# One round of weight splitting moved on ScalarE and one on VectorE in the expert loop of a hybrid layer

**Trace summary.** How to read it: one execution, slowest core, us unless ns; L and a number is a source line. 1 busy time by engine, 2 the same in 40 slices (tenths; PEclk the granted TensorE clock), 3 DMA queues, 4 the chain that set the end, 5 groups by cost and what they waited for, 6 DMA issues and landing times.

```text
span 2637.2 us, 31800 instructions
## 1 busy us (share of the span) xinstructions
PE 2437.3 (92%) x11397; PEld 1827.5 (69%) x11397; DVE 1456.7 (55%) x1576; ACT 1215.7 (46%) x1376; POOL 180.9 (7%) x181
## 2 busy tenths in 40 slices
PE   6999999899997999999998389999999999999990
PEld 6888688667886889996787366666666666666650
DVE  4322476654324234444223477777777777777764
ACT  4222333353223224333222167767666677676751
POOL 0000000000000000000000101111111111111102
PEclk9999999999998999999999689999999999999995
DMA  5333133103222224650322579999999999999985
GB/s 177 100 95 95 44 100 96 56 25 120 98 99 106 95 95 138 183 182 16 109 95 88 179 276 400 406 394 400 399 393 401 391 409 400 401 397 406 401 324 213
DMA packets 141957, 580.33 MB, mean 220 GB/s; under 512 B 24394, under 2 KB 26704, under 8 KB 86736
## 3 DMA queue, kind: packets, MB, share of 16 engines
q1 hardware_dynamic: 136528, 562.85, 57.2%
q0 software_dynamic: 5376, 16.81, 2.0%
HBM read 571.15 MB, written 25.23 MB: 226 GB/s over the span
## 4 chain that ended last, share of the span: by engine, by line
PE 67%; DMA 11%; DVE 11%; issue 5%; ACT 4%; POOL 0%; DVEq 0%; ACTq 0%; SPq 0%; POOLq 0%
PE psd L720 42%; DVE e_lo L1861 5%; PE psd L1061 5%; DMA e_raw<-in_w_down_dram 5%; DMA e_raw<-in_w_gate_dram 4%; PE psx L1033 3%; PE psx L1034 3%; ACT y_sb L1444 2%; PE psx L1018 2%; PE psx L1041 2%; PE psd L1067 1%; PE psd L1069 1%; PE psd L1068 1%; PE psd L968 1%; DMA e_raw<-in_w_up_dram 1%
## 5 line engine op out<-in xcount | busy, mean ns | idle before, releaser
L1861 DVE TENSOR_TENSOR e_lo<-e_raw,e_hi 128x2048 fp32r<-128x2048 f32 x320 | 721.3, 2287 | 142.4 <-ACT e_hi L1400 140.9
L1400 ACT ACTIVATE e_hi<-e_raw 128x2048 fp32r<-128x2048 f32 x320 | 602.9, 1913 | 120.3 <-DMA e_raw<-in_w_gate_dram 68.2
L1505 DVE TENSOR_TENSOR w_lo<-w_raw,w_hi 128x1024 fp32r<-128x1024 f32 (+1 forms) x240 | 290.9, 1213 | 656.6 <-ACT w_hi L1114 656.5
L1114 ACT ACTIVATE w_hi<-w_raw 128x1024 fp32r<-128x1024 f32 (+1 forms) x240 | 252.0, 1050 | 775.3 <-PE psd L720 775.3
L1033 PE MATMUL psx<-e_hi,xt_pair 128*128 128x512 f32 x1024 | 418.9, 409 | 14.0 <-DVE e_lo L1861 7.2
L1034 PE MATMUL psx<-e_lo,xt_pair 128*128 128x512 f32 x1024 | 407.5, 398 | 0.0
L720 PE MATMUL psd<-w_hi,act_hi 128*128 128x512 f32 (+1 forms) x832 | 320.0, 385 | 6.3 <-DVE act_lo L1566 2.3
L720 PE MATMUL psd<-w_hi,act_lo 128*128 128x512 f32 (+1 forms) x832 | 319.2, 384 | 0.0
L720 PE MATMUL psd<-w_lo,act_hi 128*128 128x512 f32 (+1 forms) x832 | 319.2, 384 | 0.0
L1033 PEld LDWEIGHTS psx<-e_hi,xt_pair 128*128 128x128 f32 x1024 | 196.7, 192 | 88.3 <-DVE e_lo L1861 39.5
L1061 PE MATMUL psd<-e_raw,he 128*64 128x512 f32 x512 | 233.2, 598 | 2.3 <-ACT y_sb L1444 2.3
(11 more groups left out here) (302 smaller groups left out, 2949.6 us busy)
## 6 DMA issues: line engine op xcount, KB each, us to landing
e_raw<-in_w_gate_dram SPq DMA_DIRECT2D x128, 1024.0 KB, 13.1
e_raw<-in_w_up_dram SPq DMA_DIRECT2D x128, 1024.0 KB, 8.1
e_raw<-in_w_down_dram SPq DMA_DIRECT2D x128, 1024.0 KB, 11.2
w_raw<-in_w_in_dram SPq DMA_DIRECT2D x72, 512.0 KB, 3.5
w_raw<-in_w_ckv_dram SPq DMA_DIRECT2D x64, 512.0 KB, 3.7
w_raw<-in_w_out_dram SPq DMA_DIRECT2D x32, 512.0 KB, 3.6
w_raw<-in_w_cq_dram SPq DMA_DIRECT2D x32, 512.0 KB, 3.6
w_raw<-in_w_co_dram SPq DMA_DIRECT2D x32, 512.0 KB, 3.6
```

Of the source, the lines that this page charges most:

```text
L1114: act.activation(w_hi[j % 2][:, :, 0:w], w_raw[j % 4][:, :, 0:w], ACT.Copy).then_inc(hi_done, 1)
L1400: act.activation(e_hi[n][:, :], raw_at(b, r)[:, :], ACT.Copy).then_inc(e_hi_done, 1)
L1505: dve.tensor_tensor(w_lo[j % 2][:, :, 0:w], w_raw[j % 4][:, :, 0:w], w_hi[j % 2][:, :, 0:w].bitcast(F32), ALU.subtract).then_inc(lo_done, 1)
L1861: dve.tensor_tensor(e_lo[n][:, :], raw_at(b, r)[:, :], e_hi[n][:, :].bitcast(F32), ALU.subtract).then_inc(e_lo_done, 1)
```

**Timings so far.**

| | us |
|---|---|
| median of 3 runs | 2644.48 |
| the runs | 2639.09, 2644.48, 2645.4 |
| the profiled execution (fastest of them) | 2639.09 |
| its span | 2637.2 |
| TensorE busy in it | 2437.3 (92%) |
| VectorE busy | 1456.7 (55%) |
| ScalarE busy | 1215.7 (46%) |
| VectorE, `e_lo` (L1861), 320 times | 721.3 |
| ScalarE, `e_hi` (L1400), 320 times | 602.9 |

**Reference program.**

```python
def expert_block(args):
    tok, e = args
    xb = x_pad[tok]
    a = jax.nn.silu(xb @ w_gate[e]) * (xb @ w_up[e])   # 2048 x 512 each
    return a @ w_down[e]                               # 512 x 2048
y_rows = lax.map(expert_block, (row_tok.reshape(nblk, MOE_BLOCK), blk_expert))
y_rows = y_rows.reshape(n_rows, D) * row_w[:, None].astype(y_rows.dtype)
y = jax.ops.segment_sum(y_rows, row_tok, num_segments=N + 1)[:N]
```

**Modification.** The order of two pieces of work is changed, and nothing of the work itself. On ScalarE `e_hi` 3 of expert b + 1 no longer stands at the end of pass b, ahead of the y rows, but at the start of pass b + 1, in its `gate_up`. On VectorE `gate_times_up` stands ahead of `e_lo` 0 of expert b + 1 rather than behind it.

```diff
             def gate_up(b, more=False):
-                for r in range(3 if more or isinstance(b, int) and b == 0 else 4, 6):
+                for r in range(3, 6):
                     e_split(b, r, more)
...
                 if ahead:
-                    for r in range(4):
+                    for r in range(3):
                         e_split(b + 1, r)
                 if behind:
                     y_rows_out(b - 1)
...
                 if behind:
                     e_split(b - 1, 11)
-                if ahead:
-                    e_split(b + 1, 0)
                 gate_times_up(b)
                 if ahead:
-                    for r in (1, 2):
+                    for r in range(3):
                         e_split(b + 1, r)
                 split_he(b)
```

**Outcome.** The edit cost 1.6% of the run time.

| | before | after |
|---|---|---|
| median, us | 2644.40 (4 runs, 2639.09 to 2645.4) | 2683.48 (4 runs, 2681.93 to 2689.16) |
| profiled execution, us | 2639.09 | 2689.75 |
| its span | 2637.2 | 2687.9 |
| time up to expert 0's transposes | 1518.4 | 1527.6 |
| 29 passes, from the transposes in pass 1 to those in pass 30 | 948.49 | 987.82 |

The changed kernel takes 1.0155 of the time (95% interval 1.0136 to 1.0176), 39 us more by the medians. The profiled executions stand 50.7 us apart. 9.2 of that lie ahead of the experts, where both kernels hold the same instructions in the same order, 39.3 in the loop and the rest behind it.

A forecast was written before the change was run, and what follows sets the result against it. The prediction took the chain from last down matmul to round 5 as the bound: 29 x 1.40 = 40.6, less 7.7 = 33 us, about 1 for the last expert, together +34, median 2678. Its range was 2668 to 2690.

The forecast's parts named there:

- The chain: Last down matmul to round 5: `e_hi` 3 behind `he_pair` delays `e_lo` 3 to 5 by 1.40 us each pass.
- One sign: VectorE in the expert loop: its wait for `e_hi` was to grow by 1.4 us a pass.
- hidden by DMA: Rival for the expert loop: DMA sets the pass and hides the change, time 2644 to 2650; chance 11%.
- faster: Rival at y rows and `he_pair`: no longer behind late weights, worth 7.7 us, time 2637; chance 6%.
- What comes back: Passes with late weights: y rows and `he_pair` go ahead of `e_hi` 3, so 7.7 us of lateness go away.
- The sum: Whole kernel: 29 x 1.40 = 40.6, less 7.7 = 33 us in the loop; with the last expert, +34 us.
- the stated range: Whole kernel: 2668 to 2690, for price 1.2 to 1.7, clock in three passes fewer or more, median spread 3 us.
- Ten or more: Rival ahead of round 3: gap lowers TensorE's clock in ten passes more, +16, 2694; slower by more 13% in all.
- VectorE at 0: VectorE's `he` ahead of `e_lo` 0: delay covered by 2.0 us ahead of round 2, 0.9 at `he_pair`; cost 0.
- The paragraph on queues: SP's loads: issued some 2 us or 1.4 us later, still in time; DMA's 32.71 us a pass stays below 33.57.
- What bounds the kernel: Expert loop: a closed chain through y rows, `he` split, three `e_lo` and round 5 sets plain passes of 32.17 us.
- the rival's step: ScalarE and VectorE edits: with memory full at 358 GB/s a core they show nothing, 2644; within hidden by DMA, 11%.

The follow-up runs named there:

- half loads: Changed kernel, with loads of down rounds 8 and 9 in the loop bringing half their columns, 1 MB less a pass: 2684.71 us, 1.0170 of before.
- transposes apart: Changed kernel, with the next expert's token transposes moved on TensorE between up rounds 6 and 7, away from the gate half's fold: 2675.91 us, 1.0121 of before.
- the kernel before with half loads: Kernel before, with loads of down rounds 8 and 9 in the loop bringing half their columns, 1 MB less a pass: 2631.99 us, 0.9958 of before.

**Why the prediction held, and where it didn't.**

The chain. "A plain pass becomes 33.57 us": 33.61. "`e_lo` 3 starts 1.40 us later": 1.41. A gap of "some 1.2 us ahead of round 3": 1.10 by the waits, 1.26 by the starts. One sign came out smaller: VectorE's waits for `e_hi` were to grow by 1.4 us a pass. Ahead of `e_lo` 3 there are 1.38 us, but over the loop the total went from 125.5 to 145.0 us, 0.7 a pass, as other waits of the same kind shrank. The rivals that it is hidden by DMA or faster are out: the pass is 33.6 with full loads and with half loads.

What comes back. The 7.7 us of lateness were to go, and but for one pass of 33.88 they did.

The sum. Forecast for the loop +33, measured +39.3: 29 x 1.44 = 41.8, less 7.7, is 34.1; three falls more than before (8 against 5) are 4.8. The clock was taken as unchanged in the sum, and that term was mis-sized by 4.8 us; the stated range had room for three falls more. Ten or more had been a rival, with the new gap as the cause. The run with the transposes apart keeps the gap and has no fall, so the gap isn't what brings a fall by itself; whether it makes falls more frequent stays open. The Trainium skill, TensorE: Matmul & The Clock Gate, "A second HAM failure mode: psum-queue depth-cycling", has small gaps between groups make the clock swing; with the transposes apart, 1.26 us of gap in each of 29 passes went with a clock of 1.00, so in this kernel the measurement is against it. The changed kernel falls in pass 5 and then in every third from 9 to 27, the kernel before with half loads in every sixth from 5 to 29, the kernel before in 6, 11, 15, 16 and 27. What picks the passes the runs don't settle.

VectorE at 0. This step failed as it was put: alone, that half costs 12 us. Its cover (2.0 us ahead of round 2, 0.9 ahead of `he_pair`) did hold, as no round 0 to 2 was waited for; in the loop it costs by weights that come later where DMA is at its limit, 6.8 us in the profile. For the rest of the 12 us no cause is shown, as 6.9 us of difference stay with half loads. The paragraph on queues asked whether a load is in time for its own `e_hi`, found room and stopped; with DMA never idle the question was the order and delay over many passes. In the whole change the longer chain covers it. Why the loop is 6.8 us longer while the DMA engines stay busy (share 1.00, 396 GB/s for 399) stays open.

What bounds the kernel. The prediction took the chain as the bound, with lateness as an addition of 7.7 us. As far as it goes this holds: with DMA eased the kernel before gains about that and no more. But it took for a small addition what is a second limit just above the first: on the mean DMA was the bound, and shortening the chain brought nothing. The sum came out all the same, because 33.57 is longer than what either limit asks, which the paragraph on queues did say. With VectorE's order as before, chains of 31.44, 32.00, 32.17 and 32.20 us a pass give loops of 945.2, 945.9, 948.5 and 947.9 us, all 32.6 to 32.7 a pass. What DMA takes for the same bytes isn't fixed either: with VectorE's part alone the plain passes are 32.17 and the loop is 955.3 us, 32.9 a pass. Only above that does the chain show: 32.82, 33.17 and 33.61 give 969, 972 and 975 to 989, as falls come on top. The Trainium skill, Perfetto Trace Analysis, "Identifying the Most-Contended Engine", goes by memory bandwidth for DMA, and by its 358 GB/s a core memory counts as full at the 401 that this core sustained over 945 us. For edits that shorten the chain the runs agree: they brought nothing until the loads were eased. From that it doesn't follow that an edit which lengthens the chain is hidden, the rival's step: the cost shows once the chain passes what DMA needs, and 33.61 passes 32.7.

**What to carry to other kernels.**

Where two limits stand within a few per cent, write both down as a time a pass: an edit that shortens the lower one brings nothing, and one that lengthens it costs only what it reaches over the higher. Work that an engine does while it waits is free; the same work behind the event that it waits for is on the path, and so is each piece queued behind it, so sum the path of every consumer and not of the first alone. A busy share, even 1.01, doesn't name the limit; ease the suspected one by a known amount and look whether plain passes change.

**What the runs showed of the hardware.**

In the 29 passes of the loop the granted clock fell to 0.50 for 3.4 us only in kernels in which 16 transposes of 64 columns (1.9 us) are followed at once by 8 matmuls of 64 columns (1.0 us), right behind them and in 3 to 11 passes of 29; in three kernels with a round of full matmuls between them it fell in none of 87 passes. The time ahead of the experts, for which all these kernels hold the same instructions, differed by up to 10 us between profiled executions, with the granted clock 0.96 or 0.97. DMA engines were counted busy for 0.99 of a stretch at 372 GB/s and 1.01 at 401 and 413.
